# Attention scores of a unit issued as one run of four matmuls, with four probability buffers

**Profile.** One profiled execution on the slowest core, in us unless ns is written; L12 is line 12 of the kernel. 1 busy time (PEld: TensorE's weight loads), 2 busy tenths in 40 slices (PEclk: granted clock), 3 DMA queues, 4 the chain that ended last, 5 costly groups with the idle time before them and its releaser, 6 DMA issues.

```text
span 781.3 us, 16077 instructions; the slowest of 8 cores (776.8 to 781.3 us)
## 1 busy us (share of the span) xinstructions
PE 751.3 (96%) x5724; PEld 395.4 (51%) x5724; DVE 370.2 (47%) x833; ACT 439.4 (56%) x807; POOL 130.0 (17%) x159
## 2 busy tenths in 40 slices
PE   4799999999999999999999999999999999999996
PEld 1354444455565555556655666556444444444442
DVE  2665555221745638457565654656532222222435
ACT  2345554477777777767877778677322222222443
POOL 1100000100100101002010100001232333222563
PEclk9999999999999999999999999999999999999998
DMA  8959893721000001001010101001592222100686
GB/s 175 251 166 239 198 204 77 124 36 29 15 2 2 15 16 29 2 2 29 3 27 1 29 2 29 1 2 29 121 189 42 41 42 37 31 15 1 200 310 245
DMA packets 42080, 58.71 MB, mean 75 GB/s; under 512 B 25969, under 2 KB 26353, under 8 KB 41746
## 3 DMA queue, kind: packets, MB, share of 16 engines
q1 hardware_dynamic: 33794, 40.11, 18.6%
q0 software_dynamic: 8064, 17.31, 14.0%
q10 hardware_dynamic: 144, 0.26, 0.1%
HBM read 60.81 MB, written 8.39 MB: 89 GB/s over the span
## 4 chain that ended last, share of the span: by engine, by line
PE 92%; DVE 2%; DMA 2%; issue 2%; ACT 1%; POOL 0%; DVEq 0%; ACTq 0%; POOLq 0%; SPq 0%
PE psum L1077 15%; PE psum L1036 15%; PE psum L1121 14%; PE psum L969 10%; PE psum L1016 10%; PE psum L960 7%; PE psum L1155 7%; PE psum L1138 7%; PE psum L1060 4%; DMA arena<-w_wide 2%; ACT arena L1212 1%; DVE arena L1361 1%; PE psum L1072 0%; PE psum L948 0%; DVE arena L1295 0%
## 5 line engine op out<-in xcount | busy, mean ns | idle before, releaser
L1197 ACT ACTIVATE arena<-psum 128x256 bf16<-128x256 f32 (+2 forms) x504 | 280.4, 647 | 83.4 <-PE psum L1016 58.6
L1036 PE MATMUL psum<-arena 128*128 128x130 bf16 x2176 | 150.4, 221 | 0.9 <-DVE arena L1420 0.8
L1036 PEld LDWEIGHTS psum<-arena 128*128 128x128 bf16 x2176 | 129.6, 98 | 32.2 <-issue 19.1
L1077 PE MATMUL psum<-arena 128*128 128x512 bf16 x512 | 135.1, 381 | 3.8 <-DVE arena L1361 2.5
L1121 PE MATMUL psum<-arena 128*128 128x512 bf16 x512 | 115.9, 379 | 0.0
L1233 ACT ACTIVATE arena<-psum,arena 128x512 f32<-128x512 f32 x64 | 44.0, 687 | 120.4 <-PE psum L1121 120.4
L1016 PE MATMUL psum<-arena 64*128 64x512 bf16 (+3 forms) x640 | 96.4, 351 | 1.2 <-ACT arena L1188 0.8
L1506 DVE SCALAR_TENSOR_TENSOR arena<-arena,psum 128x512 f32<-128x512 f32 x64 | 43.7, 687 | 112.0 <-PE psum L1138 112.0
L969 PE MATMUL psum<-arena 128*128 128x512 bf16 x384 | 91.2, 380 | 0.7 <-DVE arena L1361 0.7
L1121 PEld LDWEIGHTS psum<-arena 128*128 128x128 bf16 x512 | 50.0, 98 | 60.0
L960 PE MATMUL psum<-arena 128*128 128x512 bf16 x256 | 65.6, 402 | 7.9 <-DVE arena L1295 5.5
(11 more groups left out here) (93 smaller groups left out, 611.6 us busy)
## 6 DMA issues: line engine op xcount, KB each, us to landing
arena<-x_perm SPq DMA_DIRECT2D x48, 512.0 KB, 5.9
arena<-w_chunk POOLq DMA_DIRECT2D x42, 256.0 KB, 4.3
out_own<-arena SPq DMA_DIRECT2D x15, 512.0 KB, 3.9
arena<-w_y POOLq DMA_DIRECT2D x8, 256.0 KB, 5.8
arena<-wo_r POOLq DMA_DIRECT2D x1, 2048.0 KB, 21.0
arena<-w_wide POOLq DMA_DIRECT2D x4, 256.0 KB, 11.1
arena<-w_wide POOLq DMA_DIRECT2D x1, 1024.0 KB, 10.3
arena<-gpost SPq DMA_DIRECT2D x1, 512.0 KB, 6.6
```

Source lines behind the costliest of these rows:

```text
L1036: mm = engine.matmul(acc, lhsT=PT[n % NPT][:, 2 * kd + m, cb * 128:(cb + 1) * 128], rhs=V[:, kd * 16 + j, h, :], start=(opened.get(bk) != ...
L1077: mm = engine.matmul(bank(bk), lhsT=ring[w % NR][:, k, :], rhs=hTo[:, k, S_ORDER[t] * 512:(S_ORDER[t] + 1) * 512], start=(k == 0), stop=(k ...
L1197: ins = engine.activation(out=PT[n % NPT][:, a0:a1, c0 * 128:c1 * 128], in_=psum[:, a0:a1, c0 * 128:c1 * 128], func=AF.Exp, bias=bias, sca ...
```

**Starting point.**

| what | value |
|---|---|
| time, median of 3 | 781.79 us (781.41 to 781.86) |
| profiled execution, its own time | 782.93 us |
| its span on the slowest core (core 6) | 781.3 us; all cores 776.8 to 781.3 |
| TensorE (PE) busy | 751.3 us, 96% |
| ScalarE (ACT) busy | 439.4 us, 56% |
| VectorE (DVE) busy | 370.2 us, 47% |
| TensorE in the chain that ended last | 92% |
| score matmuls (L1016) | 640, 96.4 us busy |
| products (L1036) | 2176, 150.4 us busy |
| exponentials (L1197) | 504, 280.4 us busy |

**Computes.**

```python
h = rms_norm(x, g_pre)
q, k, v, z_a, cb, cc, cx, z_c, ga, gc = split(h @ w_in)      # 4 heads, 2 maps of d = 64 each
# differential attention, causal, with a linear position bias
s = q @ k.T * d**-0.5 - slope[h] * (qpos - kpos)             # for both maps
p = softmax(where(kpos <= qpos, s, -inf))
o = (p[map 0] - lam * p[map 1]) @ v                          # 128 wide
y_attn = (rms_norm(o, subln_gain) * (1 - lam_init) * silu(z_a)) @ w_attn_o
u = causal_depthwise_conv(cc * cx, conv_w)                   # width 3
y_conv = (cb * u * silu(z_c)) @ w_conv_o
y = sigmoid(ga + b_a) * y_attn + sigmoid(gc + b_c) * y_conv
out = x + rms_norm(y @ w_out, g_post)
```

**Patch.** Every unit's first piece is now put in 0.35 us (of the clock in `deal`) ahead of the end of the previous exponential, and once a first piece is in the order, nothing but the second piece may come behind it. The function `whole` goes. There are four probability buffers in place of three, the fourth in a region that was spare in this stage, so that the exponentials of a unit wait for the products of the unit four before it. Two bounds on the side work move: it goes ahead of the products while it leads the attention by less than 0.05 of the whole (0.3 before) and fewer than 3.5 units of exponentials (3.0) are open.

```diff
-NPT = 3
+NPT = 4
...
-PACE = 0.3
-BACKLOG = 3.0
+PACE = 0.05
+BACKLOG = 3.5
 AHEAD_MAX = 0.5
...
-WHOLE_OF = (1, 4)
+JOIN_LEAD = 0.35
...
-def whole(n):
-
-    return n in MASKED or n % WHOLE_OF[1] < WHOLE_OF[0]
...
                 _, s, h, segs, first, last = UNITS[n]
-                if p == PIECES_OF[n][0] and len(PIECES_OF[n]) == 2 and p and whole(n):
-                    prior.append(("exp", p - 1))
                 late = [x for x in KQ_LATE if x[3] == h and (x[0] == "k" or x[2] == s)]
                 t = when(*prior, *[("sideout", "kq", *x) for x in late])
+                if t is not None and p == PIECES_OF[n][0] and p:
+                    t = max(t, end["exp", p - 1] - JOIN_LEAD) if ("exp", p - 1) in end else None
                 if t is not None:
                     cands.append((t, 0, ("qk", p)))
...
+            if order["pe"] and order["pe"][-1][0] == "qk" and order["pe"][-1][1] == PIECES_OF[PIECES[order["pe"][-1][1]][0]][0]:
+                cands = [c for c in cands if c[2] and c[2][0] == "qk"]
             ready = [c for c in cands if c[0] <= now and c[2]]
...
-        pt_off = take(NPT * 4 * K)
-        PT = [reg(pt_off + i * 4 * K, 4 * K, BF16).rearrange("p (a q) -> p a q", a=4) for i in range(NPT)]
+        pt_off = take(12 * K)
...
         spare_off = take(4 * K)
+        PT = [reg(a, 4 * K, BF16).rearrange("p (a q) -> p a q", a=4) for a in (pt_off, pt_off + 4 * K, pt_off + 8 * K, spare_off)[:NPT]]
```

**After the run.** Run time went down by 1.4%.

The change took 770.83 us (769.93 to 771.17) against 781.83 us of the kernel before in the same runs: ratio 0.9855, 95% interval 0.9839 to 0.9870, a gain of 11.0 us.

A forecast was written before the change was run, and what follows sets the result against it. TensorE was taken to bound the attention stage. 72 units newly joined at 0.21 us save 15 us, less 4 to 5 us of new stalls, a gain of 10 to 11 us: 771.5 us, range 766 to 780.

The forecast's parts named there:

- TensorE as the limit: Attention stage, about 150 to 555 us: TensorE bounds it, busy 397.67 of 405 us, against ScalarE's 302.92 us.
- The price of a run: TensorE, attention stage: changing to 64-row score matmuls and back costs about 0.21 us, saved per unit joined.
- The number of runs: Attention stage: of 144 units, 48 are masked and 24 others joined already, so 72 are newly joined, worth 15 us.
- What was given back: Attention stage: new stalls, ScalarE waiting for first pairs and TensorE for the second piece's banks, allowed 4 to 5 us.
- Buffers and bounds: Attention stage: fourth buffer and smaller side-work lead leave TensorE other work while ScalarE waits; no size given.
- The way it could have been slower: Attention stage: 144 joined runs each stall TensorE 0.15 us on the running exponential, 22 us against 15, 789 us; slower 0.10.

**Why the prediction was right.**

**Main cause.** The kernel is 11.0 us faster (781.83 to 770.83 us) because TensorE goes from full-height matmuls to the 64-row score matmuls and back 71 times fewer: it has 144 unbroken runs of scores in place of 215. Each run costs it 0.209 us beside the matmuls' own time. That took 14.8 us off the attention stage, of which 4.3 us came back as stalls (a stall is what a matmul starts later than is usual for its kind); the stage went from 401.2 to 390.7 us. It is shown from both sides, in kernels that transpose all of x on TensorE and there take 792.2 us before and 780.8 us after the change. With the joined runs split again in 72 units and all else of the change kept, the kernel took 795.3 us, 14.5 us more, and its stage, less stalls, 15.0 us more. With the four buffers and the new bounds on the side work but without the joined runs it took 790.9 us, 1.3 us less than before. The joined runs without those buffers and bounds took 785.06 and 788.15 us: they carry the price, but keep only 4 to 7 us of it.

**TensorE as the limit.** The prediction read from the busy times (397.67 of 405 us) that TensorE bounds the stage. That held: with the same 4052 matmuls the stage went from 401.2 to 390.7 us while ScalarE's busy time there stayed at 303 us, and TensorE's matmuls without any stall fill 375.9 of the 390.7 us.

**The price of a run.** It was put at 0.21 us from the times of one, three and two matmuls in the chain of waits, half of it in the score matmuls and half in the first work behind them. The start-to-start times before and after give 0.209, the runs split again give 0.208. In the chain a lone pair of score matmuls takes 0.32 us and four take 0.54, and the first side matmul behind a run takes 0.32 us where one that has no run ahead of it takes 0.22. The Trainium skill, "TensorEngine Tiling (Array Packing)", section "Key Properties", says that "Changing tiling mode (not just tile) drains the TensorE". The trace agrees in that the change has a price, and adds the size: 0.095 us on entering the 64-row matmuls and some 0.11 us on leaving them. What the engine does in that time no view shows.

**The number of runs.** It was put at 72 fewer, from the rule in the code. The order on TensorE went from 215 runs to 144, so 71; one more pair of pieces had come to lie side by side before, without the rule.

**What was given back.** The prediction allowed 4 to 5 us for new stalls and the stalls rose by 4.3 us, from 10.5 to 14.8. The allowance was not worked out from rows, so that its size fits is in part luck, and its account of the stalls was only partly right. It named TensorE's wait inside a run for the second piece's banks; the stalls inside runs rose by 1.7 us. The larger part, 3.3 us, lies in the products. They wait for the copy of the accumulators of the group before (1.9 us in five waits, 0.8 us in one before the change) and for an exponential (0.7 us, none before). Stalls ahead of the runs, 0.6 us before, are gone, and those of the side work stayed (8.4 and 8.3). The prediction also called ScalarE's 102 us of idle time mostly waits for scores and gave 48.4 us for them, from a shorter window; over 150 to 560 us they were 58.6 us, a little over half, and another 23.4 us were waits for products, which the fourth buffer bears on.

**Buffers and bounds.** The prediction gave them the part of finding TensorE other work while ScalarE waits, without a number. That they are needed was right: with the joined runs but three buffers and the old bounds the stage took 396.0 us with 19.8 us of stalls, so together they carry some 5 us of the gain, though alone they carry next to none. ScalarE's waits for products ahead of the largest exponentials fell from 19.8 to 1.6 us with the change. Which of the three, buffer or either bound, does it was not tried apart, and that TensorE finds other work was not shown by itself.

**The way it could have been slower.** The prediction's way was that a joined run placed against the exponential still running would stall TensorE 0.15 us each, for 789 us. The change did not do that, but a neighbour of it is slow: with a lead of zero in place of 0.35 us, the kernel with all transposes on TensorE went from 780.8 to 811.6 us at the same 144 runs. Its stalls were 44.7 us, and only 3.1 of them inside the runs; they came out in the products (17.6) and the side work (24.0). The products waited for exponentials 18 times, 6.9 us, in place of once, 0.7 us; for the side work the reason was not traced. So a failure was near, and by another path than the one that was named. Since the lead of zero makes `deal` lay out another order throughout, the 31 us belong to that order as a whole and not to 0.35 us of delay alone.

**What to carry to other kernels.**

Where matmuls of two tile heights alternate on one TensorE, count the changes and take their price from start-to-start times or from the chain of waits, one run against two. Idle sums do not show the price, because it is counted as busy time. Joining runs means that one engine's work starts later for another, so check the engine that was not the limit, and give it slack in the same step: here another buffer and other bounds on the side work kept some 5 us that were otherwise lost. In an order that is laid out at build time, a constant of a third of a microsecond can change the whole order, and that can be worth more than the change itself.

**What was not expected of the hardware.**

The price of the change showed the same in all eight kernels that were traced: 0.095 us on entering the 64-row matmuls, whether side matmuls of 512 columns or products of 130 stood ahead of them, and some 0.11 us on leaving them. No idle time of TensorE marks it: two lone pairs and a side matmul between them stand in the trace without a gap, 0.96 us in all, where one run of four and a side matmul ahead of it take 0.54 + 0.22 = 0.76. And the order that the lead of zero gave cost 30 us of stage time, though ScalarE, whose work it put off, was no busier: 301 us of 391 in the stage of the change and 299 of 420 with a lead of zero.
